# Opening loads in seven pieces, and attention output weights used as raw fp32, in an eight-core encoder kernel

## The chip, the cores and the metric

One Trainium2 chip, eight cores, one launch. The metric is device microseconds of the slowest core. Each core computes its own 128 of the 1024 positions. Engines are called PE (matrix products), ACT, DVE, POOL (element work) and SP (issues most loads).

## The reference

Two layers of a streaming encoder trunk over `x` of (1, 1024, 1024) fp32:

```python
for i in range(DEPTH):                       # DEPTH = 2
    if m == 0: h = retention_mixer(x, ret_w_in[s], ret_gn_g[s], ret_w_out[s])
    elif m == 1: h = swa_sink_mixer(x, swa_w_in[s], swa_sinks[s], t5_table, swa_w_out[s])
    x = layer_norm(alpha * x + h, ln_mix_g[i], ln_mix_b[i])
    x = layer_norm(alpha * x + sq_relu_mlp(x, mlp_w1[i], mlp_w2[i]), ln_ffn_g[i], ln_ffn_b[i])
    gate = jax.nn.sigmoid(x @ ple_w_gate[i])
    x = x + gate * (p[i] @ ple_w_proj[i])
```

Layer 0 mixes by retention: queries and keys are turned by position tables, scores are weighted by a decay, and each position sums over all earlier ones. Layer 1 mixes by attention over a window of two chunks of 64, with 16 query heads, 2 key heads, a sink per head and a bias from a table; its output is multiplied by `swa_w_out`.

## The kernel before

Weights come in chunks of 128x1024 fp32 (512 KB) in one stream, `CHUNKS`, through raw slots that a planner hands out (`slot_plan`): SP issues the chunks in order and waits, in order, until the chunk that held the slot before has been released. Most chunks are split in two: ACT copies the chunk rounded to fp32r (`wh`, "hi"), DVE subtracts that from the raw chunk (`wl`, "lo"). A product of full precision is then three fp32r products: hi by hi, hi by lo, lo by hi (`t_form`, `w_form`, `keys`). Other chunks are "direct" (`direct`): PE reads the raw fp32 chunk itself in one product (`d_form`), and the slot is released when PE has used it. An fp32 product appears in the trace as two instructions, an fp32r product as one. Split chunks lie in six slots (`W_PLACE`) ahead of PE.

**Opening.** PE computes all keys of the first two key tiles (`keys([0, 1])`): for each of eight slices k of the features, two tiles, two halves of 512 positions, three products, so 96 products. It needs the chunks `w_k` 0 and 1 and `x_feat` 0 to 7, all split. SP loads `w_k` 0 and `x_feat` 0 in halves (L515, L516), the others whole, into four raw slots, so from the fifth chunk on a load waits for a split. ACT and DVE split the first halves by lines of their own (L1183 to L1189, L1554). POOL first loads two small tables, `t5` and `oneh` (L565), later turns the keys (`turned_keys`), then loads other constants and decay masks and turns the queries (`turned_queries`, L580).

**Middle.** Queries, scores, gates, values and output of the retention, its MLP and gate follow, with products behind one another on PE.

**Attention.** Behind the query weights of layer 1, PE's order is written by hand: first half of the queries, logits of head groups 0 and 1, second half of the queries, then for four groups: transpose of the probabilities (`turn_probs`), product with the values (`heads`), and product with the output weights (`swa_out`). ACT does the exponentials (`exps`), copies the transposed probabilities to SBUF (`turned_probs`) and rounds the heads (`heads_hi`); DVE does the row maxima (`maxima`), the scaling (`scaled_probs`), and the lows (`heads_lo`). ACT and DVE also split the eight chunks of `swa_o` and the chunks of `up1` behind them, at points of their order set by `split(...)` calls. `swa_out(g)` takes two chunks, each in two halves of three products with 512 columns. Then come a norm, the MLP of layer 1 in eight rounds (four chunks of `up1`, four of `down1`), another norm and a gate.

`keep_busy` (L747) issues fp32 products of 128 columns whose result is overwritten; it stands ahead of the two norms' transposes.

Of the kernel before, what the change touches and what calls it, by code (L numbers as in the profile page):

```python
# [73 lines left out]
RAW_OUT, RAW_LATE = 3, 3  # L74
# [50 lines left out]

def job_plan():
# [28 lines left out]
    jobs += [("logits", g, kv) for g in range(2) for kv in range(2)]  # L155
    jobs += [("swa_q", 1), ("p_turn", 0), ("q_turn", 1), ("heads", 0)]
    jobs += [("logits", g, kv) for g in range(2, GROUPS) for kv in range(2)]
    jobs += [("p_turn", 1), ("heads", 1), ("p_turn", 2), ("p_turn", 3), ("heads", 2), ("heads", 3)]
# [113 lines left out]
LATE_SINCE = OUT_SINCE + RAW_SLOTS + RAW_OUT  # L272
RAW_SINCE = IN_STREAM[NTH["swa_q", 6]]
PARTS_SINCE, PARTS_UNTIL = CHUNKS.index(("gate0", FIRST)), IN_STREAM[NTH["up1", 4]]
OUT_SLOTS = range(RAW_SLOTS, RAW_SLOTS + RAW_OUT)
# [3 lines left out]
                      {OUT_SINCE: RAW_OUT, LATE_SINCE: RAW_LATE, PARTS_SINCE: len(RAW_PARTS), RAW_SINCE: RAW_MORE},  # L279
                      dict.fromkeys(OUT_SLOTS, CHUNKS.index(("w_o", 2 * KT - 1)) - RAW_SLOTS - RAW_OUT)  # L280
                      | dict.fromkeys(LATE_SLOTS, CHUNKS.index(("up0", 3 * FIRST)))
                      | dict.fromkeys(PARTS_SLOTS, PARTS_UNTIL))
assert max(n for n, (s, _) in enumerate(RAW_PLACE) if s in OUT_SLOTS) <= CHUNKS.index(("up0", FIRST - 1))
# [4 lines left out]
RAW_NTH = [sum(s == t for t, _ in RAW_PLACE[:n]) for n, (s, _) in enumerate(RAW_PLACE)]  # L288
# [6 lines left out]
def build(nc, given, out):  # L295
    ctx = ExitStack()
    with ctx:
# [95 lines left out]
        ot = wide("ot", 12 * D, [P, KT, 2, OWN], F32R)  # L393
# [17 lines left out]

        raw += [wide(f"raw_out{i}", i * CHW, [P, CHW]) for i in range(RAW_OUT)]
# [9 lines left out]
        def sem(name):  # L422
# [7 lines left out]
        first_in, first_hi, first_lo = sem("first_in"), sem("first_hi"), sem("first_lo")  # L430
        x_first_in, x_first_hi, x_first_lo = sem("x_first_in"), sem("x_first_hi"), sem("x_first_lo")
# [24 lines left out]
        max_done, exp_done, scale_done, pt_done, ot_hi, ot_lo = (  # L456
            sem(n) for n in ("max_done", "exp_done", "scale_done", "pt_done", "ot_hi", "ot_lo"))
# [28 lines left out]

        def free(job):
            return bank_free[PLACE[job][0]]
# [16 lines left out]
        def _(sp):  # L505
# [4 lines left out]

            for n, (name, i) in enumerate(CHUNKS):
                slot, before = RAW_PLACE[n]
                if n < 2:
                    half_in = (first_in, x_first_in)[n]
                    sp.dma_start(raw[slot][:, 0:HALF], given[name][i][:, 0:HALF]).then_inc(half_in, 16)  # L515
                    sp.dma_start(raw[slot][:, HALF:CHW], given[name][i][:, HALF:CHW]).then_inc(raw_in[slot], 16)  # L516
                    continue
# [29 lines left out]
        def _(pool):  # L547
# [43 lines left out]

# [35 lines left out]
        def _(pe):  # L627
# [11 lines left out]
            def chunk():  # L639

                n = started[0]
                started[0] += 1

                if n == 0:

                    pe.wait_ge(first_lo, 1)
                else:
                    pe.wait_ge(raw_lo, SPLITS_UPTO[IN_STREAM[n]])
                return W_PLACE[n][0]
# [83 lines left out]

            def turn(job, parts):
# [33 lines left out]
            def keys(ds):  # L768
# [3 lines left out]
                for k in range(KT):  # L772
                    for n, d in enumerate(ds):
                        if k == 0:
                            slots[d] = chunk()
                        if first_keys and d == 0 and k == KT // 2:

                            pe.wait_ge(raw_lo, 1)
                        if first_keys and d == 0 and k > 0:
# [3 lines left out]
                        for f in range(2):  # L783
                            if first_keys and d == k == 0:
                                if f == 0:
                                    pe.wait_ge(x_first_lo, 1)
                                else:
                                    pe.wait_ge(raw_lo, 2)
                            b, cut = banks[d, f], slice(f * HALF, (f + 1) * HALF)
# [8 lines left out]

            keys([0, 1])
# [178 lines left out]
            def query(c):  # L978
                b = bank(("swa_q", c))
                w_form(b, 4, query_left if c == 0 else lambda k: own(xw1, k)).then_inc(bank_full[b], 1)  # L980

# [33 lines left out]
            def swa_out(g):  # L1015

                pe.wait_ge(ot_lo, g + 1)
                for c in range(2):
                    mm = w_form(outs[c], 1, lambda kv: own(ot, kv * GROUPS + g), begin=False, end=g == GROUPS - 1)
                    if g == GROUPS - 1:  # L1020
                        mm.then_inc(bank_full[outs[c]], 1)

            query(0)
# [13 lines left out]
            turn_query(0)  # L1037
            for g in range(2):
                logits(g)

            query(1)
# [1181 lines left out]
```

## Time and profile before

| | us |
|---|---|
| median of two runs | 690.35 (678.85 and 701.85) |
| the profiled execution | 678.45 |
| its span, slowest core (core 5) | 676.7 |
| spans of the eight cores | 675.2 to 676.7 |
| PE busy in the span | 652.1 (96%) |
| DVE, ACT, POOL busy | 469.2, 341.0, 60.7 |

The span runs from the first to the last instruction of a core; 1.75 us lie around it. PE is busy nearly all the time, so what counts is where it is not: how long it waits at the start, and which waits break its work in the attention and after it.

### The profile page before, as it was taken

The page shows a single profiled execution, that of the slowest core. Times are in us where ns is not written, and L with a number is a line of the kernel's source. Part 1 is how long each engine was busy: PE and PEld are TensorE (multiplying, and loading weights), DVE is VectorE, ACT ScalarE, POOL GpSimd, SP SyncE. Part 2 cuts the span into 40 slices and gives each one's busy share as a digit, 9 for nine tenths or more (in the row PEclk, how much of TensorE's full clock was granted, in tenths as well). Part 3 has the DMA queues.
Part 4 walks back from the last instruction along what each step waited for, and adds up shares of the span by engine and source line. Part 5 has one row for each costly group of instructions (what it writes and reads, how often), then busy time and mean ns, then how long its engine had stood idle before and what let it go on. Part 6 is the DMA issues. An engine that isn't in the chain of part 4 may idle for free.

```text
span 676.7 us, 10258 instructions; the slowest of 8 cores (675.2 to 676.7 us)
## 1 busy us (share of the span) xinstructions
PE 652.1 (96%) x3868; PEld 600.9 (89%) x3868; DVE 469.2 (69%) x710; ACT 341.0 (50%) x540; POOL 60.7 (9%) x76
## 2 busy tenths in 40 slices
PE   4999999999999999999999999999998889999997
PEld 2888888999999999999999999999997666888876
DVE  4464443687627797645668887666466888989887
ACT  4422221266524554314357665555255668677754
POOL 0065463400001000000200000000000000000000
PEclk9999999999999999999999999999999999999999
DMA  7954337287732855569984677777567996899980
GB/s 222 286 165 122 118 101 138 59 225 233 231 94 72 253 170 176 185 200 286 300 277 134 225 224 230 243 231 224 182 237 222 339 301 188 274 316 338 324 288 32
DMA packets 40497, 143.21 MB, mean 212 GB/s; under 512 B 4800, under 2 KB 5616, under 8 KB 40448
## 3 DMA queue, kind: packets, MB, share of 16 engines
q1 hardware_dynamic: 38160, 135.55, 64.2%
q0 software_dynamic: 2288, 7.00, 4.4%
q8 instruction: 31, 0.51, 0.3%
q14 instruction: 18, 0.15, 0.1%
HBM read 141.22 MB, written 1.31 MB: 211 GB/s over the span
## 4 chain that ended last, share of the span: by engine, by line
PE 87%; DVE 6%; DMA 2%; ACT 2%; issue 1%; POOL 1%; SPq 0%; DVEq 0%; ACTq 0%
PE ps L708 22%; PE ps L683 12%; PE ps L712 10%; PE ps L725 5%; PE ps L729 5%; PE ps L728 5%; PE ps L790 4%; PE ps L794 4%; PE ps L795 4%; PE ps L833 3%; PE ps L837 3%; PE ps L836 3%; DVE wl L1533 2%; DMA raw<-in_w_k 1%; DMA masks<-in_decay 1%
## 5 line engine op out<-in xcount | busy, mean ns | idle before, releaser
L1533 DVE TENSOR_TENSOR wl<-raw,wh 128x1024 fp32r<-128x1024 f32 x117 | 144.6, 1247 | 36.4 <-ACT wh L1164 35.6
L1164 ACT ACTIVATE wh<-raw 128x1024 fp32r<-128x1024 f32 x117 | 122.3, 1055 | 88.7 <-PE ps L708 68.4
L708 PE MATMUL ps<-xw,wh 128*128 128x384 f32 x376 | 108.2, 360 | 1.3 <-DVE wl L1533 1.3
L712 PE MATMUL ps<-xw,wl 128*128 128x192 f32 x376 | 94.2, 250 | 0.0
L708 PEld LDWEIGHTS ps<-xw,wh 128*128 128x128 f32 x376 | 70.6, 188 | 1.7 <-issue 1.5
L712 PEld LDWEIGHTS ps<-xw,wl 128*128 128x128 f32 x376 | 71.8, 191 | 0.2
L708 PE MATMUL ps<-h,wh 128*128 128x384 f32 x216 | 62.4, 361 | 0.0
L790 PE MATMUL ps<-xs,wh 128*128 128x512 f32 x128 | 52.2, 407 | 10.0 <-DVE xs L1554 9.4
L712 PE MATMUL ps<-h,wl 128*128 128x192 f32 x216 | 54.5, 252 | 0.0
L794 PE MATMUL ps<-xs,wh 128*128 128x512 f32 x128 | 51.7, 404 | 0.0
L795 PE MATMUL ps<-xs,wl 128*128 128x512 f32 x128 | 51.6, 403 | 0.0
L712 PEld LDWEIGHTS ps<-h,wl 128*128 128x128 f32 x216 | 41.3, 191 | 0.0
L708 PEld LDWEIGHTS ps<-h,wh 128*128 128x128 f32 x216 | 40.6, 188 | 0.0
L790 PEld LDWEIGHTS ps<-xs,wh 128*128 128x128 f32 x128 | 24.9, 194 | 16.6 <-issue 9.7
L795 PEld LDWEIGHTS ps<-xs,wl 128*128 128x128 f32 x128 | 24.8, 194 | 6.0
L794 PEld LDWEIGHTS ps<-xs,wh 128*128 128x128 f32 x128 | 24.8, 194 | 5.6
L725 PE MATMUL ps<-wh,xt 128*128 128x512 f32 x62 | 25.9, 418 | 1.9 <-DVE wl L1533 1.3
L1533 DVE TENSOR_TENSOR wl<-raw_window,wh 128x1024 fp32r<-128x1024 f32 x19 | 22.6, 1220 | 3.2 <-ACT wh L1164 2.9
L1178 ACT ACTIVATE lo_half<-ps 128x192 f32<-128x192 f32 x40 | 13.0, 326 | 23.3 <-PE ps L712 23.3
L729 PE MATMUL ps<-wh,xt 128*128 128x512 f32 x62 | 24.4, 394 | 0.0
L728 PE MATMUL ps<-wl,xt 128*128 128x512 f32 x62 | 24.4, 393 | 0.0
L833 PE MATMUL ps<-dec,wh 128*128 128x384 f32 x72 | 24.1, 335 | 0.0
(346 smaller groups left out, 1522.2 us busy)
## 6 DMA issues: line engine op xcount, KB each, us to landing
raw<-in_down SPq DMA_DIRECT2D x41, 512.0 KB, 4.8
raw<-in_up SPq DMA_DIRECT2D x35, 512.0 KB, 6.9
raw<-in_w_g SPq DMA_DIRECT2D x16, 512.0 KB, 4.8
raw<-in_x_tok SPq DMA_DIRECT2D x16, 512.0 KB, 4.8
raw<-in_w_v SPq DMA_DIRECT2D x16, 512.0 KB, 4.5
raw_window<-in_up SPq DMA_DIRECT2D x9, 512.0 KB, 5.7
raw_window<-in_down SPq DMA_DIRECT2D x9, 512.0 KB, 8.8
raw<-in_w_q SPq DMA_DIRECT2D x8, 512.0 KB, 6.8
```

The lines of the kernel that those rows point to most:

```text
L683: mm = pe.matmul(ps[:, b, 0:columns], w[:, k % KT * P:(k % KT + 1) * P], right(k), start=k == 0, stop=end)
L708: first = pe.matmul(ps[:, b, 0:2 * WIN], wh[s][:, w], x, start=k == 0, stop=False)
L712: mm = pe.matmul(ps[:, b, WIN:2 * WIN], wl[s][:, w], x[:, 0], start=False, stop=k == chunks * KT - 1)
L725: first = pe.matmul(ps[:, b, :], xh_, w_hi, start=begin and c == a == 0, stop=False)
L728: release(pe.matmul(ps[:, b, :], xh_, w_lo, start=False, stop=False))
L729: mm = pe.matmul(ps[:, b, :], xl_, w_hi, start=False, stop=end and c == chunks - 1 and a == 1)
L790: first = pe.matmul(ps[:, b, :], wh[s][:, w], xs[:, 0, k, cut], start=k == 0, stop=False)
L794: pe.matmul(ps[:, b, :], wh[s][:, w], xs[:, 1, k, cut], start=False, stop=False)
L795: mm = pe.matmul(ps[:, b, :], wl[s][:, w], xs[:, 0, k, cut], start=False, stop=k == KT - 1)
L833: first = pe.matmul(to, wh[s][:, w], hi, start=j == 0, stop=False)
L1164: act.activation(wh[slot][:], raw[r][:], ACT.Copy).then_inc(raw_hi, 1)
L1533: dv.tensor_tensor(lo, src, hi.bitcast(F32), ALU.subtract).then_inc(raw_lo, 1)
```

## The change

1. The first four chunks (`w_k` 0, `x_feat` 0, `w_k` 1, `x_feat` 1) are loaded and split in seven pieces in a new order, each with its own semaphore. Four more raw slots hold them, so the first eight chunks wait for no slot. The counters of the ordinary stream are raised by four after the last piece.
2. Ahead of the first keys PE issues 11 `keep_busy` products, waits for the first piece's low, and issues 5 more. The first slice's products are then ordered by what arrives.
3. POOL loads `t5` and `oneh` behind the first turned keys.
4. `swa_o` becomes direct: the heads are copied once, as fp32 (`heads_out`), without lows, and `swa_out` is one fp32 product a half instead of three fp32r ones. The chunks are no longer split.
5. The order of the attention is new on PE, ACT and DVE: all query chunks are split before the first queries leave; a quarter of the second queries' products stands ahead of the first logits; the exponentials stand behind the heads' copies; `up1` 0 to 4 are split within the attention.

```diff
-    return chunk[0] in ("w_o", "ple_w0", "gate0", "swa_kv") or (chunk[0] == "up0" and chunk[1] < FIRST)
+    return chunk[0] in ("w_o", "ple_w0", "gate0", "swa_kv", "swa_o") or (chunk[0] == "up0" and chunk[1] < FIRST)
...
+FIRST_CHUNKS = 4
+FIRST_PIECES = [(0, 0, 2 * P), (1, 0, HALF), (1, HALF, CHW), (2, 0, 2 * P), (3, 0, CHW), (0, 2 * P, CHW), (2, 2 * P, CHW)]
```

On SP:

```diff
+            for piece, (n, start, end) in enumerate(FIRST_PIECES):
+                (name, i), (slot, before) = CHUNKS[n], RAW_PLACE[n]
+                sp.dma_start(raw[slot][:, start:end], given[name][i][:, start:end]).then_inc(first_in[piece], 16)
```

On POOL:

```diff
-            for dst, src in ((t5, "t5_table"), (oneh, "onehot")):
-                pool.dma_start(dst[:], given[src]).then_inc(rows_in, 16)
...
             turned_keys(0)
+            for dst, src in ((t5, "t5_table"), (oneh, "onehot")):
+                pool.dma_start(dst[:], given[src]).then_inc(rows_in, 16)
```

On PE:

```diff
+            def w_direct(b, left, end):
+                w = direct_chunk()
+                for a in range(2):
+                    mm = pe.matmul(ps[:, b, :], left(a), w[:, a * HALF:(a + 1) * HALF], start=False, stop=end and a == 1)
+                    if a == 0:
+                        release(mm)
+                owed[0] += 1
+                return mm
...
+                        if first_keys and d == 0 and k > 1:
                             pe.wait_ge(raw_lo, CHUNKS.index(("x_feat", k)) + 1)
+                        elif first_keys and k == 1:
+                            pe.wait_ge(first_lo, 5)
+                        elif first_keys and d == 1:
+                            pe.wait_ge(first_lo, 4)
...
+            pe.wait_ge(const_set, 1)
+            keep_busy(("k", 0, 0), 11, average)
+            pe.wait_ge(first_lo, 1)
+            keep_busy(("k", 0, 0), 5, average)
             keys([0, 1])
...
+            b = bank(("swa_q", 1))
+            w_form(b, 1, lambda k: own(xw1, k), end=False)
             for g in range(2):
                 logits(g)
-            query(1)
+            w_form(b, 3, lambda k: own(xw1, 2 + k), begin=False).then_inc(bank_full[b], 1)
+            residual(1)
             turn_probs(0)
             turn_query(1)
             heads(0)
-            residual(1)
             for g in range(2, GROUPS):
                 logits(g)
+            for c in range(2):
+                swa_out(0, c)
             turn_probs(1)
-            swa_out(0)
             heads(1)
             turn_probs(2)
-            swa_out(1)
+            for c in range(2):
+                swa_out(1, c)
+            heads(2)
             turn_probs(3)
-            heads(2)
+            swa_out(2, 0)
             heads(3)
-            swa_out(2)
-            swa_out(3)
+            swa_out(2, 1)
+            for c in range(2):
+                swa_out(3, c)
```

On ACT, the attention:

```diff
+            split(NTH["swa_q", 7])
             query(0)
             warm(ACT.Exp)
             exps(0)
             query(1)
             turned_probs(0)
+            heads_out(0)
+            exps(1)
             exps(2)
+            split(first_up)
             turned_probs(1)
+            heads_out(1)
             exps(3)
             turned_probs(2)
+            split(first_up + 1)
+            heads_out(2)
             turned_probs(3)
+            split(first_up + 2)
+            heads_out(3)
+            split(first_up + 4)
```

On DVE, the attention:

```diff
             maxima(0)
             maxima(1)
             scaled_probs(0)
+            queries_out(1)
+            maxima(2)
             scaled_probs(1)
             maxima(3)
             scaled_probs(2)
+            split(first_up)
             scaled_probs(3)
+            split(first_up + 4)
```

## Rows read from the trace of the kernel before

**Rows 1.** Waits of PE, whole program: us in total, times, longest us.

```profile
PE ps L790 <- DVE xs L1554: 9.4, 1, 9.4
...
PE ps L708 <- DVE wl L1533: 1.3, 1, 1.3
```

**Rows 2.** Waits of PE, attention stretch 519 to 555 us.

```profile
PE ps L725 <- DVE ot L1984: 2.5, 3, 1.6
PE ps L993 <- DVE qw L1938: 2.0, 1, 2.0
PE ps L725 <- DVE wl_spin L1533: 0.8, 1, 0.8
PE ps L725 <- DVE wl L1533: 0.7, 1, 0.7
```

**Rows 3.** Waits, 556 to 575 us, first MLP products of layer 1.

```profile
PE ps L725 <- DVE wl L1533: 0.8, 2, 0.6
...
PE ps L725 <- DVE wl_spin L1533: 0.4, 1, 0.4
```

**Rows 4.** Timeline of PE, profiled core 5: start us, length us, what.

```profile
9.41 0.77 PE L790 MATMUL ps<-xs,wh 128*128 128x512 f32 x1 [9.41 <-DVE xs L1554]
```

**Rows 5.** Stretches of core 5: busy (products) by engine, granted clock, DMA.

```profile
9.40:16.80 7.40, 6.84 (x15) 4.94 (x16) 5.23 (x5) 4.23 (x4) 0.00 (x0) 1.00 0.89 259
16.80:46.50 29.70, 29.70 (x129) 24.10 (x128) 16.07 (x21) 9.48 (x11) 7.72 (x8) 1.00 0.78 240
```

**Rows 6.** Timeline of PE, opening, core 1.

```profile
9.62 0.76 PE L790 MATMUL ps<-xs,wh 128*128 128x512 f32 x1 [9.62 <-DVE xs L1554]
...
12.73 0.50 PE L790 MATMUL ps<-xs,wh 128*128 128x512 f32 x1 [0.22 <-DVE wl L1533]
```

**Rows 7.** Timeline of PE, opening, core 4.

```profile
8.31 0.77 PE L790 MATMUL ps<-xs,wh 128*128 128x512 f32 x1 [8.31 <-DVE xs L1554]
...
15.70 0.63 PE L795 MATMUL ps<-xs,wl 128*128 128x512 f32 x1
16.13 0.48 PE L790 MATMUL ps<-xs,wh 128*128 128x512 f32 x1
```

**Rows 8.** Timeline of ACT, opening, core 5.

```profile
3.40 0.63 ACT L1183 ACTIVATE wh<-raw 128x512 fp32r<-128x512 f32 x1 [1.16 <-DMA raw<-in_w_k]
...
7.91 0.63 ACT L1187 ACTIVATE xs<-raw 128x512 fp32r<-128x512 f32 x1 [3.17 <-DMA raw<-in_x_feat]
...
10.49 1.06 ACT L1164 ACTIVATE wh<-raw 128x1024 fp32r<-128x1024 f32 x1 [1.25 <-DMA raw<-in_w_k]
```

**Rows 9.** Timeline of DVE, opening, core 5.

```profile
13.31 3.73 DVE L1533 TENSOR_TENSOR xs<-raw,xs 128x1024 fp32r<-128x1024 f32 x3 [0.50 <-ACT xs L1149]
```

**Rows 10.** DMA, 0 to 20 us: GB/s per half us; issues, us to landing.

```profile
GB/s 0 0 0 57 319 377 271 63 94 178 173 196 123 344 283 303 336 320 262 369 303 270 254 254 262 352 352 197 123 131 311 336 107 221 180 270 352 213 360 311
...
oneh<-in_onehot POOLq DMA_DIRECT2D x1, 24.0 KB, 5.0
```

**Rows 11.** Timeline of POOL behind the first turned keys.

```profile
52.45 0.59 POOL L580 TENSOR_TENSOR qr<-summed,cosb 128x192 f32<-128x192 f32 x1 [2.40 <-DVE summed L1544]
```

**Rows 12.** Timeline: 32 raw fp32 products of 192 columns, on PE.

```profile
497.90 10.56 PE L683 MATMUL ps<-xn,raw_part 128*128 128x192 f32 x64
```

**Rows 13.** Timeline: one fp32 product of 384 columns, on PE.

```profile
278.93 0.83 PE L849 MATMUL ps<-sums,average 128*128 128x384 f32 x2
```

**Rows 14.** Timeline of PE: last product of the output weights.

```profile
553.90 0.39 PE L729 MATMUL ps<-wh,ot 128*128 128x512 f32 x1
```

**Rows 15.** Timeline of DVE: two groups' maxima begin.

```profile
523.55 0.76 DVE L1959 TENSOR_TENSOR prob<-ps,bias 128x256 f32<-128x256 f32 x2 [0.55 <-PE ps L993]
...
525.74 0.75 DVE L1959 TENSOR_TENSOR prob<-ps,bias 128x256 f32<-128x256 f32 x2
```

**Rows 16.** Groups of ACT, 519 to 555 us: busy us, mean ns.

```profile
L1405 ACT ACTIVATE prob<-prob,per_row 128x128 f32<-128x128 f32 x16 | 6.2, 391 | 5.7 <-DVE per_row L1969 5.7
```

**Rows 17.** DMA, 580 to 660 us: GB/s per 2 us.

```profile
GB/s 322 244 274 252 307 246 266 268 250 313 344 369 317 367 342 328 354 340 301 356 346 350 340 360 334 354 330 365 229 324 305 336 328 332 344 315 334 328 250 2
```

More of the change, by code:

```diff
@@ L153, in job_plan @@
     jobs += [("swa_o", c) for c in range(2)] + [("q_turn", 0)]
-    jobs += [("logits", g, kv) for g in range(2) for kv in range(2)]
-    jobs += [("swa_q", 1), ("p_turn", 0), ("q_turn", 1), ("heads", 0)]
+    jobs += [("swa_q", 1)] + [("logits", g, kv) for g in range(2) for kv in range(2)]
+    jobs += [("p_turn", 0), ("q_turn", 1), ("heads", 0)]
     jobs += [("logits", g, kv) for g in range(2, GROUPS) for kv in range(2)]
-    jobs += [("p_turn", 1), ("heads", 1), ("p_turn", 2), ("p_turn", 3), ("heads", 2), ("heads", 3)]
+    jobs += [("p_turn", 1), ("heads", 1), ("p_turn", 2), ("heads", 2), ("p_turn", 3), ("heads", 3)]
     jobs += [("x2_turn", 0), ("x2_turn", 1), ("up1", 0), ("x2_turn", 2), ("x2_turn", 3)]
@@ L272 @@
 LATE_SINCE = OUT_SINCE + RAW_SLOTS + RAW_OUT
+X_LAST = CHUNKS.index(("x_feat", KT - 1))
+FIRST_SLOTS = range(RAW_SLOTS, RAW_SLOTS + RAW_FIRST)
 RAW_SINCE = IN_STREAM[NTH["swa_q", 6]]
 PARTS_SINCE, PARTS_UNTIL = CHUNKS.index(("gate0", FIRST)), IN_STREAM[NTH["up1", 4]]
[L275 removed]
+OUT_SLOTS = range(FIRST_SLOTS.stop, FIRST_SLOTS.stop + RAW_OUT)
 LATE_SLOTS = range(OUT_SLOTS.stop, OUT_SLOTS.stop + RAW_LATE)
@@ L286 @@
 PART_LAST = {j: max(n for n, (s, _) in enumerate(RAW_PLACE) if s == slot) for j, slot in zip(RAW_PARTS, PARTS_SLOTS)}
-RAW_NTH = [sum(s == t for t, _ in RAW_PLACE[:n]) for n, (s, _) in enumerate(RAW_PLACE)]
+RAW_NTH = [sum(s == t for t, _ in RAW_PLACE[FIRST_CHUNKS:n]) for n, (s, _) in enumerate(RAW_PLACE)]
 AHEAD = ahead_plan(W_PLACE)
@@ L410, in build @@
         wl += [wl_window, wl_split, wl_far, wl_spin, wl_turns, wl_masks]
+        raw += [far(f"raw_first{i}", i * CHW, [P, CHW]) for i in range(RAW_FIRST)]
         raw += [wide(f"raw_out{i}", i * CHW, [P, CHW]) for i in range(RAW_OUT)]
@@ L485, in head_sums, with first_piece @@
             return (sums, sums_last)[h % 2]
+        def first_piece(piece):
+            n, start, end = FIRST_PIECES[piece]
+            src, part = raw[RAW_PLACE[n][0]][:, start:end], slice(start, end)
+            if CHUNKS[n][0] == "x_feat":
+                return src, xs[:, 0, CHUNKS[n][1], part], xs[:, 1, CHUNKS[n][1], part]
+            s = W_PLACE[IN_STREAM.index(n)][0]
+            return src, wh[s][:, part], wl[s][:, part]
         def free(job):
@@ L1013, in heads, with swa_out @@
                 mm.then_inc(bank_full[b], 1)
[L1015 to L1023, printed above, removed]
+            def swa_out(g, c):
+                pe.wait_ge(ot_done, g + 1)
+                mm = w_direct(outs[c], lambda kv: ot[:, kv * GROUPS + g, :], g == GROUPS - 1)
+                if g == GROUPS - 1:
+                    mm.then_inc(bank_full[outs[c]], 1)
+            b = bank(("swa_q", 0))
+            w_form(b, 4, query_left).then_inc(bank_full[b], 1)
             for c in range(2):
@@ L1128, in _ @@
         def _(act):
-            done = [2, 1]
+            done = [FIRST_CHUNKS, 2]
             warmed = [0]
@@ L1181, in _ @@
             warm(ACT.Copy)
-            act.wait_ge(first_in, 16)
-            act.activation(wh[0][:, 0:HALF], raw[0][:, 0:HALF], ACT.Copy).then_inc(first_hi, 1)
-            act.wait_ge(raw_in[0], 16)
-            act.activation(wh[0][:, HALF:CHW], raw[0][:, HALF:CHW], ACT.Copy).then_inc(raw_hi, 1)
-            act.wait_ge(x_first_in, 16)
-            act.activation(xs[:, 0, 0, 0:HALF], raw[1][:, 0:HALF], ACT.Copy).then_inc(x_first_hi, 1)
-            act.wait_ge(raw_in[1], 16)
-            act.activation(xs[:, 0, 0, HALF:S], raw[1][:, HALF:S], ACT.Copy).then_inc(raw_hi, 1)
+            for piece in range(len(FIRST_PIECES)):
+                src, hi, _ = first_piece(piece)
+                act.wait_ge(first_in[piece], 16)
+                act.activation(hi, src, ACT.Copy).then_inc(first_hi, 1)
+            act.sem_inc(raw_hi, FIRST_CHUNKS)
             split(NTH["w_k", 2])
@@ L1510, in _ @@
         def _(dv):
-            done, step = [2, 1], [0]
+            done, step = [FIRST_CHUNKS, 2], [0]
             def chain(ins):
@@ L1942, in queries_out @@
                 dv.sem_inc(free(job), 1)
-            split(NTH["swa_q", 6])
             queries_out(0)
             dv.wait_ge(late_in, 16 * LATE)
+            first_up = NTH["up1", 0]
             def both(a, g):
```

112 lines of the change are left out of this document (37 added, 75 removed).

## The prediction

> **What bounds the kernel now.** I read the waits of PE first, because PE is busy nearly all the span and each microsecond in which it waits is a microsecond of the kernel unless a later stage is held by something else. Over the whole program PE waits once for 9.4 us, for the first data; between the opening and the attention it waits for little more than 1.3 us [rows 1]. So what the opening gains passes through the whole middle to the attention. In the attention PE waits 6.0 us in four groups: 2.5 for the lows of the heads, 2.0 for the first queries, 0.8 and 0.7 for splits that DVE still has to do [rows 2]. In the first products of the MLP behind it there are 0.8 + 0.4 = 1.2 us more, all for splits [rows 3].
>
> Then the opening itself, in order of time. The first product starts at 9.41 [rows 4]. To 16.8 only 15 products run, from then on 129 in 29.70 us, one each 0.230 us [rows 5]. On core 4 two neighbours still start 0.43 apart at 15.70 and 16.13 [rows 7]: the ratio is that of TensorE's two levels, 1.2 and 2.4 GHz, though the granted clock is shown as 1.00 in both stretches [rows 5]. On core 4 the step comes 7.8 us after the first product, on core 1 3.1 us after it, at 12.73 [rows 6, 7], on core 5 7.4. By count: 96 products in the first keys, 15 done by 16.8, 81 left at 0.230, so they end at 16.8 + 18.6 = 35.4.
>
> All sums are against the profiled execution, 678.45 us. The median shown, 690.35, is the middle of 678.85 and 701.85; the profiled execution stands with the first of the two, and my forecast is for executions of that kind.
>
> **The opening, part by part.** *The data.* ACT starts on the first 256 KB at 3.40, on the first half of `x_feat` 0, which makes 768 KB in all, at 7.91, and on the chunk that makes 1536 KB at 10.49 [rows 8]. In the new order the products of slice 0 need 768 KB in all, of which the first 384 KB (a quarter of `w_k` 0, half of `x_feat` 0) lie mostly ahead of the slow patch. The products of slice 1 need `x_feat` 1, which makes 1280 KB: between the two starts above that is 7.91 + 2.58 x 512/768 = 9.6. One split on ACT is 1.06 [rows 8], on DVE 3.73/3 = 1.24 [rows 9], so slice 1 starts at 11.9. Slice 2 needs `x_feat` 2, and by then the same four chunks as before are ahead of it in the queue, so I take its time from the trace: the second of DVE's three subtractions from 13.31, done at 15.8 [rows 9]. From there six slices of 12 products are left: 72 x 0.230 = 16.6, end at 32.4. Against 35.4 that is **3.0 us less**. Later slices come faster than PE takes them (one per 2.8 us), since the loads of the first eight chunks no longer wait for slots. The two loads after them wait until the last piece is split, near 13 us; by then some 2 MB are still queued ahead, 8 us at the 259 GB/s of the trace [rows 5].
>
> *The products ahead.* 11 + 5 fp32 products of 128 columns. 32 such products of 192 columns took 10.56 us [rows 12], 0.33 each, so 0.22 at 128 columns and 0.44 at the lower level. Started before the first data are there at 3.40 [rows 8], 11 of them end by about 6 to 8, the other 5 take 1.1 to 2.2: in the worst case the first real product comes near 9, no later than now. Their cover is the wait for data: slice 1 can't start before 11.9 anyway, and 12 products of slice 0 at 0.43 are 5.2 us. What they are worth is the clock: a step 3.1 to 7.8 us after PE's first product would come before slice 1 rather than at 16.8. If they did not bring it, slices 1 and 2 would run at 0.43 and some 2.8 of the 3.0 us were lost. Bounds of the opening: 0 to 4.6 us (next sentence but one).
>
> *The tables.* Between 3.5 and 6.5 us the loads move at 63 to 196 GB/s, some 0.4 MB, where about 300 follow; `oneh`, issued by POOL with `t5` near 2 us, lands 5.0 us later, as the patch ends [rows 10]. If the tables are its cause, moving them takes 3 - 0.41/0.3 = 1.6 us out, and the opening gains 4.6. I don't count that: the other cores have the tables too, and the trace shows the two side by side, not one by the other. Where the tables go, POOL waits 2.40 us ahead of the first turned queries [rows 11], which hides two issues; without that cover the queries would be later by about a microsecond, and the scores, which PE reaches long after, behind them.
>
> **The attention.** *Price of the raw product.* The trace has no fp32 product of 512 columns. Three fp32r products are 3 x 0.230 = 0.69 [rows 5]. By the 32 products of 192 columns the raw one is 0.33 x 512/192 = 0.88 [rows 12]; a single one of 384 columns took 0.83 with its tail [rows 13], which by the same rule is at most 1.11; no dearer than three is the lower end, 0.69. I take 0.88, as it comes from a run of 32. Sixteen halves: 16 x 0.19 = **3.0 us more** on PE (0 to 6.7).
>
> *What goes.* Eight copies of 1.06 on ACT and eight subtractions of 1.24 on DVE [rows 8, 9], 8.5 and 9.9 us, and four lows of the heads. Wait by wait [rows 2]: the 2.0 for the queries gets 6 products of the second queries (1.4 us) and loses a split that stood ahead of it: 0 to 0.6 left, I take 0. The 2.5 for lows and the 0.7: no lows, no splits; logits 2 and 3 stand ahead of the first output products: 0. The 0.8: both last query chunks are split before: 0. New waits: `heads(1)` needs the copy of the transposed probabilities, which ACT does behind `exps(2)` and the first `up1` split: about 1.0 by replaying the queues with the durations of the trace, and 0.5 more at groups 2 and 3. So 6.0 become 1.5, **4.5 us less**; a first product after a wait is some 0.1 longer (0.50 against the usual 0.39, rows of one kind: [rows 6] against [rows 14]), four of them fewer, 0.4. Net 3.0 - 4.5 - 0.4 = **1.9 us less**; the last output product, at 553.90 [rows 14], would come at 552 in the old time. Bounds: 5 less (price 0.69, no new wait at all) to 6.7 more (1.11, waits as before).
>
> *Direct slots.* SP's loads of `up1` 7 and later wait until PE has used an output chunk rather than until DVE has split it, up to 5 us later by the replay. What hides it: these chunks are used some 20 us later, and `up1` 1 to 4, split some 3 chunks earlier, free their slots earlier.
>
> **Behind it.** With `up1` 0 to 4 split ahead (before: 0 and 1), the 1.2 us of [rows 3] go: **1.2 us less** (0 to 1.6).
>
> **Sum.** 678.45 - 3.0 - 1.9 - 1.2 = 672.35, so **672 us**, 0.9% less.
>
> **The rivals.**
>
> *The tables made the slow patch.* For: the times of [rows 10]; against: they move 26 KB. Result 672.35 - 1.6 = 670.8, say 671. The Trainium skill ("DMA: Bandwidth & Descriptors", Latency and other measured facts) gives a mechanism of this kind: two of the sixteen DMA engines tend to be slower, as a best guess because the rings of software-issued DMAs load their ports. No run here shows it yet.
>
> *No gain at the start, or none behind it.* Either the step of the clock comes late again, or eleven loads in flight share the engines so that `x_feat` 1 lands no sooner: 678.45 - 1.9 - 1.2 = 675.4. Or the last stage is held by loads: it moves 313 to 369 GB/s from 600 us on [rows 17], and six products per 512 KB chunk, 1.38 us, would take 380. Then the 3.1 us of attention and MLP are lost: 675.4 too. Against: in that stage PE waits for splits, in its first rounds only [rows 3], and the slots hold many chunks.
>
> *The waits stay.* The change does not do what it says in the attention: other waits take the place of the 6.0 us, and the raw products cost 3.0: 678.45 - 3.0 + 3.0 - 1.2 = 677.3.
>
> *ACT's new order makes the four groups serial (slower).* `exps(1)` and `exps(3)` stand behind a head's copy, so ACT may start a group only when PE has finished the one before. Each group would then show PE its maxima, 525.74 - 523.55 = 2.2 [rows 15], and its exponentials, 6.2/4 = 1.55 [rows 16], and as much again as some turn and copy: 4.5 x 4 = 18 us of waits instead of 6. 678.45 - 3.0 + 3.0 + 12 - 1.2 = 689. It is slower than before from 6.0 + 1.2 = 7.2 us of waits on. Against: the maxima of group 1 are done before, and the output products of a group, 3.5 us, cover most of the next group's chain.
>
> **How the numbers follow.** Main case 0.50 (its own range 669 to 676), tables 0.20 (671), no gain at one end 0.14 (675.4), waits stay 0.10 (677.3), serial 0.06 (up to 689). The range from 667 to 678.5 holds all but the serial case and a few in a hundred below. Faster by over 2% means under 664.9, which needs the opening at its best and the attention at 5 less: 0.05. Slower by over 2% is over 692: 0.03. Within 2%, about what a measurement of this kernel can tell from no change: 0.92.
>
> **What would show it.** Opening: the 0.230 spacing before slice 1, slice 2 from about 15.8, first keys done near 32.4; a start of slice 2 by 14.2 and no slow patch says tables. Attention: raw instructions of 512 columns 0.44 apart, 32 of them; PE's waits 519 to 555 at 1.5 in sum, the longest ahead of `heads(1)`. Behind: no wait for splits in the first two MLP rounds. The forecast is wrong if the raw product is over 1.1 us, if PE waits on transposed probabilities in each group, or if PE waits for loads after 560.

## The result, and the profile after

The changed kernel took 0.9908 of the time of the kernel before (95% interval 0.9889 to 0.9927): faster by 0.9%. Of the 678.45 us of the profiled execution that leaves 672.2; the fastest execution took 671.71. In some executions of either kernel the two cores of a pair run at a lower granted clock than the others (in the profiled one of the changed kernel cores 0 and 1, at 0.967 and 0.966), so ratios are taken without such executions, spans from cores with a clock of 0.99 or more, and the trace is read on core 5, as before.

Where the time went, on core 5 of both (starts of PE's instructions; "attention" is from the turn of the values of layer 1 to the last output product's successor):

| | before | after | difference |
|---|---|---|---|
| up to the attention | 519.05 | 516.06 | -3.0 |
| attention | 35.08 | 31.69 | -3.4 |
| from there to the first `up1` product | 3.93 | 3.92 | 0 |
| from `up1` to the end | 118.64 | 117.83 | -0.8 |
| span | 676.7 | 669.5 | -7.2 |

The opening on PE, core 5 (start, length, what), which answers to [rows 4]:

```profile
1.09 4.90 PE L772 MATMUL ps<-average 128*128 128x128 f32 x22 [1.09 <-DVE average L1582]
6.56 1.38 PE L772 MATMUL ps<-average 128*128 128x128 f32 x10 [0.57 <-DVE wl L1586]
8.42 0.51 PE L816 MATMUL ps<-xs,wh 128*128 128x512 f32 x1 [0.48 <-ACT xs L1225]
...
9.48 0.40 PE L816 MATMUL ps<-xs,wh 128*128 128x512 f32 x1
9.71 0.40 PE L820 MATMUL ps<-xs,wl 128*128 128x512 f32 x1
...
12.38 0.51 PE L824 MATMUL ps<-xs,wh 128*128 128x512 f32 x1 [0.57 <-DVE xs L1586]
...
16.07 0.51 PE L824 MATMUL ps<-xs,wh 128*128 128x512 f32 x1 [0.64 <-DVE xs L1568]
```

The small products fill 1.1 to 7.9 us, and from slice 0 on neighbours start 0.23 apart, the spacing of the higher level, where before they were 0.43 apart until past 16 us on this core and core 4 ([rows 7]), until 14.6 on core 0 and until 11.3 to 12.6 on the other five. Slice 1 starts at 12.38 and slice 2 at 16.07, each behind a wait of 0.6 for its features. So PE now waits for data, with the higher level already there. The same in stretches (columns as in [rows 5]):

```profile
12.30:16.00 3.70, 3.05 (x12) 2.18 (x12) 2.97 (x4) 1.75 (x3) 0.00 (x0) 1.00 1.03 303
16.00:46.50 30.50, 30.43 (x137) 25.15 (x138) 19.64 (x26) 11.35 (x13) 9.33 (x11) 1.00 0.71 232
```

Slices 0 and 1 are done by 16 us, and from then on PE is busy without a break. ACT's timeline, which answers to [rows 8], and the loads (GB/s per half us from 0), which answer to [rows 10]:

```profile
5.63 0.42 ACT L1225 ACTIVATE wh<-raw_first 128x256 fp32r<-128x256 f32 x1 [3.40 <-DMA raw_first<-in_w_k]
7.74 1.29 ACT L1225 ACTIVATE xs<-raw_first 128x512 fp32r<-128x512 f32 x2 [1.69 <-DMA raw_first<-in_x_feat]
...
10.01 1.06 ACT L1225 ACTIVATE xs<-raw_first 128x1024 fp32r<-128x1024 f32 x1 [0.67 <-DMA raw_first<-in_x_feat]
...
13.69 1.06 ACT L1189 ACTIVATE xs<-raw 128x1024 fp32r<-128x1024 f32 x1 [0.93 <-DMA raw<-in_x_feat]
```

```profile
GB/s 0 0 0 0 47 150 18 31 170 41 76 238 209 315 361 420 410 344 408 399 401 379 336 352 352 344 344 279 246 320 270 311 221 246 328 336 385 393 287 295
```

The slow patch of the loads is still there, from 2 to 5.5 us, though no table is loaded in it; on this core it now falls on the very first piece, which ACT gets at 5.63 (before: 3.40). The loads as a whole start slower than before: as means over the eight cores 0.44 MB have moved by 6 us, against 0.85 MB, and by 14 us 3.3 against 3.2. So slices 0 and 1 come earlier not because bytes come faster but, by the prediction's count, because they need fewer. The third feature chunk reaches ACT at 13.69, and that, split on ACT and then DVE, is slice 2's start.

The attention: PE's waits from 513 to 549 us, as [rows 2], and from 549 to 572, as [rows 3]:

```profile
PE ps L1044 <- issue: 1.3, 2, 1.0
PE ps L762 <- DVE prob L2012: 0.3, 1, 0.3
```

```profile
PE ps L740 <- DVE wl L1568: 0.8, 2, 0.6
```

6.0 us of waits have become 1.6, the longest, 1.0, ahead of the heads of group 1 (L1044); of the 1.2 for splits in the first MLP products 0.8 are left. The profile names no releaser for the longest ("issue"). On ACT, as foreseen, the copy of the transposed probabilities stands behind a split that runs from 532.20 to 533.24, and ends at 533.72. The raw products in PE's timeline:

```profile
528.70 1.98 PE L753 MATMUL ps<-raw_window,ot 128*128 128x512 f32 x4
530.52 1.88 PE L753 MATMUL ps<-raw_queries,ot 128*128 128x512 f32 x4
532.24 0.60 PE L762 MATMUL ps<-idt,prob 128*128 128x128 f32 x4
533.82 0.69 PE L1044 MATMUL ps<-pt,vn 128*64 128x64 f32 x16 [0.98 <-issue]
534.77 0.66 PE L762 MATMUL ps<-idt,prob 128*128 128x128 f32 x4 [0.27 <-DVE prob L2012]
535.26 3.60 PE L753 MATMUL ps<-raw_far,ot 128*128 128x512 f32 x8
538.79 0.69 PE L1044 MATMUL ps<-pt,vn 128*64 128x64 f32 x16
```

Eight instructions from 535.26 to 538.79 are 0.44 each, and a half takes two of them: 0.88.

### The profile page after: what moved, and what is told of

It is laid out like the page before. It is cut to its first block, busy times and chain, and to the rows that moved or that the text cites. A ratio compares the mean times of both kernels' runs of the same rounds, so it can differ in the third digit from the quotient of the medians.

```text
span 681.8 us, 10265 instructions; the slowest of 8 cores (667.6 to 681.8 us)
## 1 busy us (share of the span) xinstructions
PE 668.9 (98%) x3884; PEld 614.4 (90%) x3884; DVE 459.2 (67%) x699; ACT 335.0 (49%) x533; POOL 60.7 (9%) x76
## 4 chain that ended last, share of the span: by engine, by line
PE 91%; DVE 3%; DMA 2%; issue 1%; ACT 1%; POOL 1%; SPq 0%; DVEq 0%; ACTq 0%
PE ps L723 22%; PE ps L698 11%; PE ps L727 10%; PE ps L740 6%; PE ps L744 6%; PE ps L743 6%; PE ps L824 4%; PE ps L829 4%; PE ps L828 4%; PE ps L871 3%; PE ps L875 3%; PE ps L874 3%; PE ps L753 2%; PE ps L855 2%; DMA raw<-in_x_feat 1%; PE ps L762 1%
## 5 line engine op out<-in xcount | busy, mean ns | idle before, releaser
L1568 DVE TENSOR_TENSOR wl<-raw,wh 128x1024 fp32r<-128x1024 f32 x115 | 142.2, 1249 | 32.6 <-ACT wh L1204 31.6
L1204 ACT ACTIVATE wh<-raw 128x1024 fp32r<-128x1024 f32 x115 | 120.6, 1057 | 85.9 <-PE ps L723 70.3
L824 PE MATMUL ps<-xs,wh 128*128 128x512 f32 x126 | 50.2, 398 | 2.0 <-DVE xs L1568 1.4
L829 PE MATMUL ps<-xs,wl 128*128 128x512 f32 x126 | 49.8, 395 | 0.0
L828 PE MATMUL ps<-xs,wh 128*128 128x512 f32 x126 | 49.7, 395 | 0.0
L824 PEld LDWEIGHTS ps<-xs,wh 128*128 128x128 f32 x126 | 23.7, 188 | 8.6 <-DVE xs L1568 1.9
L740 PE MATMUL ps<-wh,xt 128*128 128x512 f32 x60 | 27.0, 449 | 1.9 <-DVE xt L2060 1.1
L828 PEld LDWEIGHTS ps<-xs,wh 128*128 128x128 f32 x126 | 23.7, 188 | 5.4
L744 PE MATMUL ps<-wh,xt 128*128 128x512 f32 x60 | 25.6, 426 | 0.0
L875 PE MATMUL ps<-dec,wl 128*128 128x384 f32 x72 | 23.8, 331 | 0.0
```

The source lines that it names most:

```text
L740: first = pe.matmul(ps[:, b, :], xh_, w_hi, start=begin and c == a == 0, stop=False)
L744: mm = pe.matmul(ps[:, b, :], xl_, w_hi, start=False, stop=end and c == chunks - 1 and a == 1)
L824: first = pe.matmul(ps[:, b, :], wh[s][:, w], xs[:, 0, k, cut], start=k == 0, stop=False)
L828: pe.matmul(ps[:, b, :], wh[s][:, w], xs[:, 1, k, cut], start=False, stop=False)
L829: mm = pe.matmul(ps[:, b, :], wl[s][:, w], xs[:, 0, k, cut], start=False, stop=k == KT - 1)
L1204: act.activation(wh[slot][:], raw[r][:], ACT.Copy).then_inc(raw_hi, 1)
```

## The experiments

My theory: the parts add up. The opening gains by the higher clock level before slice 1 and by earlier data; the attention gains because the raw weights take work from ACT and DVE and the new order puts products where PE waited. Against it stand: the weights alone, or the order alone, bring the attention's gain; the tables hold up the loads; only one of the opening's edits counts.

All results together. Slice 2 and the first keys' end are the starts of the 25th product and of the one behind the 96 of the first keys, means over the eight cores of one profiled execution (behind it the latest core); the attention is the range over cores in us; the last column is the median span of the cores chosen as above, in all executions, less that of the kernel before on the same chip (675.8 to 676.2, from 36 to 111 readings; the changed kernels have 24 to 80).

| kernel | slice 2 | first keys' end | attention | span |
|---|---|---|---|---|
| before | 17.65 | 34.40 (35.63) | 35.1 to 35.6 | |
| changed | 15.80 | 32.66 (33.61) | 31.6 to 32.1 | |
| r_after: changed, again | 16.45 | 33.64 (36.06) | 31.6 to 31.9 | -6.4 |
| a_opening | 15.86 | 32.71 (33.16) | 35.1 to 35.6 | -1.9 |
| a_attention | 18.46 | 35.20 (37.18) | 31.6 to 32.1 | -4.4 |
| a_raw | 17.79 | 34.54 (35.82) | 34.9 to 35.4 | -0.4 |
| u_split | 16.12 | 33.00 (33.93) | 35.4 to 37.1 | -1.6 |
| u_slots | 20.24 | 38.87 (41.09) | 31.6 to 32.1 | -0.5 |
| u_whole | 17.54 | 34.29 (36.34) | 31.6 to 32.0 | -6.0 |
| u_no_warm | 16.56 | 33.35 (34.82) | 31.6 to 32.9 | -6.2 |
| u_tables | 16.44 | 33.49 (35.80) | 31.6 to 32.2 | -6.4 |
| r_tables: u_tables, again | 16.38 | 33.25 (33.98) | 31.6 to 32.3 | -5.9 |
| b_order | 15.65 | 32.62 (33.24) | 31.7 to 32.0 | -6.4 |
| b_both | 15.77 | 32.84 (33.70) | 31.7 to 32.5 | -6.0 |

### Each half alone

The kernel before with the opening's part of the diff, and with the attention's part:

```diff
+FIRST_PIECES = [(0, 0, 2 * P), (1, 0, HALF), (1, HALF, CHW), (2, 0, 2 * P), (3, 0, CHW), (0, 2 * P, CHW), (2, 2 * P, CHW)]
+RAW_FIRST, RAW_OUT, RAW_LATE = 4, 3, 3
+            keep_busy(("k", 0, 0), 11, average)
...
```

> The kernel before with the opening alone: seven pieces, the products ahead, the four extra raw slots, the tables behind the turned keys. Theory (the parts add up): 3.0 us less than before, ratio 0.9956; the last product of the layer-1 queries comes 3.0 earlier, the stage from there to the last output product stays at 35.1 us. Rival (what the opening wins is handed to a later stage that loads hold): ratio 0.999 or more, with new waits of PE between 60 and 520 us. Rival (the earlier loads also help the attention): ratio 0.991, with the attention stage near 32.

```diff
+    return chunk[0] in ("w_o", "ple_w0", "gate0", "swa_kv", "swa_o") or (chunk[0] == "up0" and chunk[1] < FIRST)
+    jobs += [("swa_q", 1)] + [("logits", g, kv) for g in range(2) for kv in range(2)]
...
```

> The kernel before with the attention's part alone: raw fp32 output weights and the new order. Theory: the attention stage goes from 35.1 to 31.7 us and 0.8 us less behind it, 4.2 us in all, ratio 0.9938; the opening as before (first keys end near 35.4). Rival (the last stage needs the loads that the opening brought forward): 3.4 won in the attention and given back behind it, ratio 0.998 or more, with waits of PE for raw chunks behind 560 us.

Spans fell by 1.9 and 4.4, together 6.3, and the whole change by 6.4: the parts add up, and neither half shortens the other's stage. The opening's half was smaller than expected (1.9 for 3.0), the attention's as expected (4.4 for 4.2).

### Weights without order, order without weights

The raw weights in the order of before, and the new order with three products of split weights, their splits put between its steps:

```diff
-                mm = w_form(outs[c], 1, lambda kv: own(ot, kv * GROUPS + g), begin=False, end=g == GROUPS - 1)
+                mm = w_direct(outs[c], lambda kv: ot[:, kv * GROUPS + g, :], g == GROUPS - 1)
```

> The kernel before with the output weights raw fp32 and nothing else: the opening of before, and in the attention the order of jobs on PE, ACT and DVE of before, less the copies, the subtractions and the lows that are no longer needed. Theory: the raw products cost PE 16 x 0.17 = 2.7 us, of the 6.0 us of waits the 2.0 ahead of the first queries stay and the 2.5 for lows and the 0.7 for a split go, some of them into waits for the heads' copies: the attention stage 34 to 36 us, ratio 0.998 to 1.001. Rival (the weights alone bring the gain, the order nothing): stage 31.7, ratio 0.994.

```diff
-                mm = w_direct(outs[c], lambda kv: ot[:, kv * GROUPS + g, :], g == GROUPS - 1)
+                mm = w_form(outs[c], 1, lambda kv: own(ot, kv * GROUPS + g), begin=False, end=g == GROUPS - 1)
...
+            split(first_out + 1)
```

> The changed kernel with the output weights split again: three products in place of one raw one, heads copied and subtracted in two parts, the splits of the output chunks put between the steps of the new order, up1 0 alone split ahead. Opening and order of jobs on PE as in the changed kernel. Theory: 2.7 us less of products, and the waits for splits and lows come back, 4 to 7 us: attention stage 33 to 36 us, ratio 0.993 to 0.997 against the kernel before. Rival (the order alone brings the gain, the raw weights only cost): stage 29 to 31 us, ratio 0.987 to 0.990.

Waits of PE in the attention, core 5, of a_raw and then of u_split:

```profile
PE ps L1003 <- DVE qw L1944: 2.0, 1, 2.0
PE ps L725 <- DVE wl_spin L1539: 0.8, 1, 0.8
PE ps L738 <- ACT ot L1431: 0.6, 1, 0.6
...
```

```profile
PE ps L740 <- DVE ot L1986: 4.8, 3, 2.6
PE ps L1044 <- issue: 1.0, 2, 0.7
PE ps L740 <- DVE wl L1568: 0.2, 1, 0.2
```

Weights alone: the 2.5 for lows are gone, the 2.0 ahead of the first queries and the split of 0.8 stay, 0.6 for the heads' copies is new, and the dearer products eat the rest: 0.4 us won. Order alone, with the splits placed as they are here: the queries' wait is gone, but ACT and DVE still have the splits and the lows to do, PE comes to them sooner and waits 4.8 for lows; its spans, 1.6 under before, are about those of the opening alone (1.9). Neither by itself is worth more than 0.4 us, both together take 3.6 us out of the stage: the weights free ACT and DVE, the order uses that. Both rivals fall; u_split's 0.9976 (674.3 / 675.9) is a little above what I had expected (0.993 to 0.997), its stage of 35.4 to 37.1 reaches above 33 to 36, and its trace shows why (PE's timeline, then a stretch, core 5):

```profile
530.90 0.79 PE L740 MATMUL ps<-wh,ot 128*128 128x512 f32 x1 [2.56 <-DVE ot L1986]
531.49 0.63 PE L743 MATMUL ps<-wl,ot 128*128 128x512 f32 x1
531.92 0.63 PE L744 MATMUL ps<-wh,ot 128*128 128x512 f32 x1
...
533.99 0.39 PE L743 MATMUL ps<-wl,ot 128*128 128x512 f32 x1
```

```profile
530.90:535.00 4.10, 4.10 (x12) 3.30 (x13) 3.66 (x12) 2.33 (x10) 0.00 (x0) 0.63 0.97 323
```

Behind the wait of 2.56 the products start 0.43 apart, and the granted clock of the 4.1 us that follow is 0.63 (the stretch in the second fence): PE went on at the lower level, seven products took 3.1 us instead of 1.6, and the wait cost 1.5 us more than it lasted.

### The opening, edit by edit

Four extra slots taken away:

```diff
-RAW_FIRST, RAW_OUT, RAW_LATE = 4, 3, 3
+RAW_FIRST, RAW_OUT, RAW_LATE = 0, 3, 3
```

> The changed kernel without the four extra raw slots at the start: the loads of the third feature chunk and of all behind it wait until a piece's slot has been split, so the third feature chunk is issued when the first weight chunk is done with, near 12 us. Theory (slice 2 is held by that chunk): it starts 2 to 4 us later, at 18 to 20, ratio 0.994 to 0.997. Rival (the loads share the bandwidth, fewer in flight land the first ones sooner): slices 1 and 2 not later than in the changed kernel, ratio 0.991 or less.

Ratio 1.0003 (0.9991 to 1.0015): nearly the whole gain of both halves is gone. Loads and PE of core 7 (GB/s per 0.6 us from 0; PE's timeline; the stretch 22.0 to 27.1):

```profile
GB/s 0 0 0 212 358 116 20 10 126 142 186 324 360 370 403 394 283 138 36 15 0 0 0 0 0 0 0 130 362 348 403 109 314 164 130 335 416 273 130 157
```

```profile
22.05 0.79 PE L823 MATMUL ps<-xs,wh 128*128 128x512 f32 x1 [6.35 <-DVE xs L1567]
22.64 0.63 PE L827 MATMUL ps<-xs,wh 128*128 128x512 f32 x1
23.07 0.63 PE L828 MATMUL ps<-xs,wl 128*128 128x512 f32 x1
```

```profile
22.00:27.10 5.10, 5.05 (x12) 3.99 (x13) 2.26 (x2) 2.89 (x3) 0.00 (x0) 0.52 0.94 230
```

From 12 to 16 us nothing is loaded at all: the slots are given back when the last of the seven pieces is split, where before the first chunk's slot came free as soon as that chunk was split. Slice 2 waits 6.35 us, and behind it runs at the lower level (0.52 granted, 0.43 a product). The theory held in kind, and the loss was larger than its ranges (slice 2 4.4 later for 2 to 4, ratio 1.0003 for 0.994 to 0.997). So with one release behind all seven pieces the slots are held longer, and the extra slots pay for that.

Two weight chunks in one piece each:

```diff
-FIRST_PIECES = [(0, 0, 2 * P), (1, 0, HALF), (1, HALF, CHW), (2, 0, 2 * P), (3, 0, CHW), (0, 2 * P, CHW), (2, 2 * P, CHW)]
+FIRST_PIECES = [(0, 0, CHW), (1, 0, HALF), (1, HALF, CHW), (2, 0, CHW), (3, 0, CHW)]
```

> The changed kernel with five opening pieces in place of seven: the two weight chunks are loaded and split whole, the two feature chunks as changed. Theory: slice 0 and slice 1 start 1 to 1.5 us later (384 KB more ahead of each), but slice 2, which waits for the third feature chunk behind the same bytes, stays at 15.8 to 16.4, since slices 0 and 1 at the higher level have slack before it: 0 to 0.5 us lost, ratio 0.991. Rival (the pieces are most of the gain): slice 2 at 17 or later, ratio 0.993 or more.

By the trace my theory fell: slice 2 came at 17.54 and the first keys ended 1.6 later than in the first execution of the changed kernel, 0.65 later than in the second. On core 6:

```profile
12.75 0.79 PE L824 MATMUL ps<-xs,wh 128*128 128x512 f32 x1 [2.57 <-DVE wl L1586]
13.35 0.63 PE L828 MATMUL ps<-xs,wh 128*128 128x512 f32 x1
13.77 0.63 PE L829 MATMUL ps<-xs,wl 128*128 128x512 f32 x1
```

In the middle of slice 0 PE waits 2.57 us for the second weight chunk, whole on ACT and DVE, and then runs at the lower level to 18 us, which I had not thought of; on four other cores products behind the first six are 0.43 apart as well, until 15.6 to 16.6 us. Over all executions the loss is small and within the 0 to 0.5 us expected: the spans gain 6.0 where the changed kernel's gain 6.4, the ratio is 0.9923 (0.9904 to 0.9942). The run shows one thing more: with whole weight chunks 0.88 MB have moved by 6 us (mean over the cores), as in the openings of before (0.77 to 0.85 in three executions), while all ten executions whose first piece is a quarter of a chunk have 0.42 to 0.53. So the slower start goes with the pieces; by what mechanism is not shown.

Without the 16 small products:

```diff
-            pe.wait_ge(const_set, 1)
-            keep_busy(("k", 0, 0), 11, average)
-            pe.wait_ge(first_lo, 1)
-            keep_busy(("k", 0, 0), 5, average)
```

> The changed kernel without the 16 small products ahead of the first keys; pieces, slots, tables and attention as changed. Times below are means over the cores: in the changed kernel the 25th product of the first keys (slice 2) starts at 15.8 us and the 97th, the first one behind them, at 32.7; in the kernel before 17.5 and 34.4. Theory (the products bring the higher clock level before slice 1): without them slice 1 runs at 0.43 us a product, slice 2 starts at 17.4 or later and the first keys end at 34.3, 1.6 us lost; ratio against the kernel before 0.993. Rival (the pieces are the gain and PE waits for data anyway): slice 2 still at 15.8 to 16.2, ratio 0.991.

```profile
8.52 0.79 PE L816 MATMUL ps<-xs,wh 128*128 128x512 f32 x1 [8.52 <-ACT xs L1221]
9.11 0.63 PE L820 MATMUL ps<-xs,wl 128*128 128x512 f32 x1
...
13.38 0.57 PE L829 MATMUL ps<-xs,wl 128*128 128x512 f32 x1
13.79 0.40 PE L824 MATMUL ps<-xs,wh 128*128 128x512 f32 x1
14.02 0.40 PE L828 MATMUL ps<-xs,wh 128*128 128x512 f32 x1
```

On core 0 slice 0 runs at 0.43, then the level rises, and slice 1 runs at 0.23: it starts 2 us later, but slice 2 (16.58 here) not much, since its data are there at about 16 anyway. The means lie 0.8 (slice 2) and 0.7 (end) behind the first execution of the changed kernel and a little ahead of the second at the end; the spans gain 6.2, 0.2 less than the changed kernel's, the ratio is 0.991 (0.9891 to 0.9928). The rise of the clock is shown; its worth, 1.6 expected, is at most half of that, and 0.2 can't be told from nothing. The rival is nearer.

The tables first again, twice:

```diff
+            for dst, src in ((t5, "t5_table"), (oneh, "onehot")):
+                pool.dma_start(dst[:], given[src]).then_inc(rows_in, 16)
```

> The changed kernel with the two small tables loaded first again, by POOL ahead of the turned keys, as in the kernel before. Theory (the slow patch of the loads has another cause, since it is there in the changed kernel too): no change, slice 2 at 15.8 and the first keys' end at 32.7 within 0.4 us, ratio against the kernel before 0.991. Rival (the tables hold up the first pieces): the first products and slices 1 and 2 each 0.6 to 1.6 us later, ratio 0.993.

> The kernel with the tables loaded first again, once more, beside an execution of the changed kernel on the same chip. The first time slice 1 started at 12.29 and slice 2 at 16.44 (means over the cores) against 11.89 and 15.80 in the changed kernel, between the two theories. If the tables hold up the loads, slices 1 and 2 are later again by 0.4 and 0.6 us than in the changed kernel beside it; if it was the spread from one execution to the next, the two differ by less than 0.3 or the other way round.

> The changed kernel itself once more, on the same chip as the three runs before, for the spread: slice 2 at 15.5 to 16.2 and the first keys' end at 32.3 to 33.1 (means over the cores), attention 31.6 to 31.8, the stretch behind it 117.8 to 118.2 us; ratio 0.991.

The first time slice 2 was 0.64 later than in the changed kernel; the second time, beside it on one chip, 0.07 earlier, and the first keys' end 33.25 against 33.64. Ratios 0.9913 and 0.9936 (0.9903 to 0.997) against 0.9922 (0.9893 to 0.995). That is the spread between executions. The tables are not the cause of the slow patch, and moving them gains nothing that these runs can tell; what makes it was not tried, beyond what u_whole shows of the pieces. The changed kernel's own spread was wider than I expected of it (33.64 for 32.3 to 33.1): on two cores PE waited 1.81 and 2.87 us ahead of slice 2 and then needed 4.45 and 4.24 us for its twelve products instead of 2.9. The second of them, core 6:

```profile
17.82 0.80 PE L824 MATMUL ps<-xs,wh 128*128 128x512 f32 x1 [2.87 <-DVE xs L1568]
```

Which edit brings the opening's 1.9 us is thus not shown. Without the small products 0.2 is given back, without the pieces of the weight chunks 0.4, with the tables first nothing that can be told; the 5.9 of the slots are measured with the pieces in place. The kernel before with the four extra slots alone, and the changed kernel without pieces and small products at once, were not tried, so the slots may be most of the gain, or pieces and small products may each stand in for the other.

### An attempt at more

Ten pieces, the third feature chunk ahead of the last 512 columns of the two weight chunks; then also the first `up1` split moved behind the heads of group 1 on ACT and DVE:

```diff
+FIRST_CHUNKS = 5
+FIRST_PIECES = [(0, 0, 2 * P), (1, 0, HALF), (1, HALF, CHW), (2, 0, 2 * P), (3, 0, CHW), (0, 2 * P, 4 * P), (2, 2 * P, 4 * P), (4, 0, CHW), (0, 4 * P, CHW), (2, 4 * P, CHW)]
```

> The changed kernel with ten opening pieces: the third feature chunk is a piece too and is loaded ahead of the last 512 columns of the two weight chunks, 512 KB earlier, and slice 2 waits for its piece alone. In the changed kernel PE waits 0.3 to 1.4 us ahead of slice 2, which starts at 15.8 (mean over the cores). Theory (slice 2 is held by that chunk's landing): it starts at 14.8 to 15.2, right behind slice 1, the first keys end near 31.8, 0.85 us earlier; ratio against the kernel before 0.9895. Rival (the splits or the higher rate ahead hold it, or slice 3 becomes the late one): the first keys end at 32.4 to 32.9, ratio 0.991.

```diff
-            split(first_up)
             turned_probs(1)
             heads_out(1)
             exps(3)
             turned_probs(2)
-            split(first_up + 1)
+            split(first_up)
             heads_out(2)
```

> The changed kernel with the ten pieces of the run before, and in the attention ACT's and DVE's split of the first up1 chunk moved behind the transposed probabilities and the heads of group 1 (one chunk fewer split ahead of the MLP). Theory: the wait of 0.98 us ahead of the heads of group 1 falls by 0.3 to 0.4, as the copy of the probabilities no longer stands behind a split of 1.04 but still follows PE's turn; attention 31.2 to 31.4, with the opening's 0.85 a ratio of 0.989. Rival (the split that is now missing is missed behind: PE waits for it in the first MLP round): 0.4 won in the attention, 0.4 or more lost in the stretch behind 551 us, ratio as the run before.

b_order: ratio 0.99 (0.9854 to 0.9946), slice 2 at 15.65, 0.15 and 0.8 ahead of the two executions of the changed kernel and not at 15.2 or sooner, the first keys' end at 32.62 as in the better of them. The theory fell: 512 KB fewer ahead of that chunk bring nothing that these runs can tell. b_both, PE on core 0:

```profile
532.19 0.69 PE L1046 MATMUL ps<-pt,vn 128*64 128x64 f32 x16 [0.73 <-issue]
533.39 0.66 PE L762 MATMUL ps<-idt,prob 128*128 128x128 f32 x4 [0.52 <-DVE prob L2013]
```

The wait at the heads went from 0.98 to 0.73, and the next, for the probabilities of group 2 from DVE, from 0.27 to 0.52: the same sum, 1.25. DVE's chain of the group decides when PE goes on, and what ACT gains ahead of it is waited for one step later; and from the last output product to the first `up1` product every core now needs 4.16 us instead of 3.93. Neither is shown to be better than the changed kernel.

## Why the prediction came out as it did

The forecast was 672 us, and 0.9908 x 678.45 is 672.2. But its terms missed, in opposite directions: opening 1.9 for 3.0, attention 3.6 for 1.9, behind it 0.8 for 1.2; 6.3 for 6.1. That the sum came out so close is luck.

**The opening: mis-sized, through its base.** On core 5 the steps came near what was worked out: the first keys' end fell from 35.63 (35.4 by count) to 32.91 (32.4), slice 1 was at 12.38 (11.9), slice 2 at 16.07 (15.8). What failed is "81 left at 0.230, so they end at 16.8 + 18.6 = 35.4" as the base for all cores: core 5 was the latest of eight, the mean was 34.40, since the level rose earlier on others, as [rows 6] had shown for core 1. The mean gain is 1.7, that of the spans 1.9. The step "the first 384 KB [...] lie mostly ahead of the slow patch" fell as well: on core 5 ACT got the first 128 KB only at 5.63, in the patch, and the loads had moved half as much by 6 us as before.

**The products ahead.** "If they did not bring it, slices 1 and 2 would run at 0.43 and some 2.8 of the 3.0 us were lost" fell: without them 0.2 us of span were lost, because the level rises by itself during slice 0 on seven of the eight cores and the data of slice 2 swallow most of the rest.

**The slots.** Told in half a sentence (the loads no longer wait for them) and given no price; by u_slots 6 us hang on them. I had compared with the kernel before, where slots came free earlier, and not asked what seven pieces do without them.

**The tables** fell as a rival. The Trainium skill ("DMA: Bandwidth & Descriptors", Latency and other measured facts) offers the rings of software-issued DMAs as a best guess for slow engines; the loads here show the same patch with and without such DMAs ahead of them.

**The raw product and the waits: near what was worked out.** 0.88 us a half; waits from 6.0 to 1.6 (1.5 forecast), the longest, 0.98, ahead of `heads(1)` (about 1.0). The other 0.5 was placed at groups 2 and 3: 0.27 came at group 2, 0.30 ahead of `heads(0)`, none at group 3.

**The restarts: the mis-sized term of the attention.** "Some 0.1 longer, four of them fewer, 0.4" took only the first product after a wait. Timeline of PE of the kernel before:

```profile
527.99 0.40 PE L729 MATMUL ps<-wh,xw 128*128 128x512 f32 x1
529.19 0.50 PE L725 MATMUL ps<-wh_spin,xw 128*128 128x512 f32 x1 [0.80 <-DVE wl_spin L1533]
529.52 0.39 PE L728 MATMUL ps<-wl_spin,xw 128*128 128x512 f32 x1
```

From 527.99 to 529.52 two products take 1.53 us where in flow they take 0.46: 1.07 lost, of which the profile calls 0.80 a wait. The last product before a wait runs out its full 0.40 with nothing behind it, and that is lost too. Worked out like this the seven waits of before cost 1.8 us beyond their idle time, the three of after 0.4. With the short waits that [rows 2] leave out, the idle time fell from 6.26 to 1.55. So 3.0 - 4.7 - 1.4 = -3.1 of the -3.4 measured on core 5; 0.3 I can't place.

**Behind it: a third of the waits.** "The 1.2 us of [rows 3] go": 0.8 are left. By the count of products in both traces, the wait that went (0.37) was for `up1` 3, and those that stay (0.61 and 0.16) are for `up1` 6 and the first chunk of `down1`, none of which is among the chunks split ahead. The stretch fell by 0.8, twice the idle time that went (0.37); running out and starting again explain some 0.27 of the rest.

**The serial rival** did not come: no wait of a group is longer than 1.0. **The direct slots** cost nothing that a wait shows. **The bounds** don't follow from their own terms: with no new wait and a price of 0.69 the attention gains 6.0 + 0.4 = 6.4 us, not 5, and even then 4.6 + 6.4 + 1.6 = 12.6 us stay short of the 13.55 down to 664.9. So the chance of 0.05 below it had no sum behind it.

## What to carry to other kernels

Where PE waits both because helpers are busy and because the order gives it nothing else, take the work away and reorder in one edit: either alone may show little (here 0.4 us and nothing). Count a wait of PE in a kernel like this as its idle time plus some 0.27 us for running out and starting again (0.14 to 0.35 in these traces), and more where the clock falls behind it. Who cuts an early load into pieces should look at when its slot is given back and at how much has moved in the first microseconds, and who takes a base for a gain should take it from all cores, not from the profiled one.

## What the runs showed that I had not expected

The clock falls back in the middle of a program that else runs at the higher level: behind waits of 6.35 and 2.56 us the next products started 0.43 apart, with a granted clock of 0.52 and 0.63 in the stretches above. The Trainium skill ("TensorE: Matmul & The Clock Gate", HAM oscillation — how this bites in real kernels) says that waits for data between bursts of products do this; the trace agrees. The length of a wait alone does not tell: behind the 2.0 us ahead of the first logits in the kernel before [rows 2] products start 0.23 apart again, behind 1.81 us ahead of slice 2 in r_after 0.43. In the opening of the kernel before, the same spacing of 0.43 stood beside a granted clock of 1.00 [rows 5, 7], so there the spacing and not the clock's column tells the level.
